# Four buffers for late ada columns, chunk ends one slot later, and layernorm and value evictions shared anew between ScalarE and VectorE

## What was changed

- The late ada columns go through four buffers instead of two; the buffers now lie at `o_T`, in memory that the convolution's UT takes later. Their first loads wait for the last x tile to be scaled and for the sixteen early columns, and GpSimd clears UT's edge in slot 45, after the late columns.
- ScalarE's squares and GpSimd's normalisation at a chunk's end stand three slots behind the end instead of two, and the `tail` piece eight instead of seven.
- The sixteen normalised tiles XN are written by ScalarE (scale RSL, bias NMR, which VectorE makes in one operation) over six slots, instead of by VectorE over four.
- In the `xt` pieces the identity of the second half (LZP[1]) is made by VectorE; the bank is free when VectorE's product is done instead of when ScalarE is done.
- The value banks with odd t are emptied by VectorE (`values_odd`) instead of by ScalarE.

```diff
--- before.py
+++ after.py
@@ -176,7 +176,7 @@
 
 
 SK = 2
-TAIL_LAG = 7
+TAIL_LAG = 8
 BUDGET = [6.1, 6.1, 6.9, 6.9, 6.9]
 LN_SLOTS = 11
 GAP_COST = 2
@@ -272,6 +272,7 @@
         ssA, tvA, rsA, ssB, tvB, rsB, ssC, tvC, rsC = [V(alloc(64), F32, 16) for _ in range(9)]
         MV = V(alloc(128), F32, 16, 2)
         BST = V(alloc(384), F32, 16, 6)
+        NMR = V(alloc(64), F32, 16)
         TVL = V(alloc(64), F32, 16)
         RSL = V(alloc(64), F32, 16)
         LGH = V(alloc(32), F32, 4)
@@ -352,7 +353,7 @@
         t4 = V(188.25 * KB, F32, 384, parts=4)
         hank = V(164.5 * KB, F32, 4, 256)
 
-        WAL = [V(o_AN + 8 * KB + i * 4096, F32, 1024) for i in range(2)]
+        WAL = [V(o_T + i * 4096, F32, 1024) for i in range(4)]
 
         WGA = [V((193 + 2 * i) * KB, BF16, 8, 128) for i in range(7)] + [V(145 * KB, BF16, 8, 128)]
         WOA = V(o_BW, BF16, 4, D)
@@ -383,7 +384,7 @@
         d_pk, d_cbc, d_lam, d_tab, d_scr, d_hank, d_cbb = [sem("d_" + n) for n in
                                                           ("pk", "cbc", "lam", "tab", "scr", "hank", "cbb")]
         d_wad = [sem("d_wad%d" % i) for i in range(8)]
-        d_wal = [sem("d_wal%d" % i) for i in range(2)]
+        d_wal = [sem("d_wal%d" % i) for i in range(4)]
         d_x = [sem("d_x%d" % i) for i in range(16)]
         d_wv, d_wglu, d_woc, d_woa, d_wout, d_fg = [sem("d_" + n) for n in ("wv", "wglu", "woc", "woa", "wout", "fg")]
         d_wqk = [sem("d_wqk%d" % i) for i in range(2)]
@@ -402,15 +403,15 @@
         p_ga, p_oa, p_x1 = sem("p_ga"), sem("p_oa"), sem("p_x1")
         p_fa, p_fu, p_fo = sem("p_fa"), sem("p_fu"), sem("p_fo")
 
-        a_k, a_ut = sem("a_k"), sem("a_ut")
+        a_k, a_ut, a_xn = sem("a_k"), sem("a_ut"), sem("a_xn")
         a_cth, a_cp1, a_lam, a_eb, a_sq1, a_v, a_p = (sem("a_cth"), sem("a_cp1"), sem("a_lam"), sem("a_eb"), sem("a_sq1"), sem("a_v"), sem("a_p"))
         a_q, a_tg, a_xz, a_cg, a_sqd, a_ta = (sem("a_q"), sem("a_tg"), sem("a_xz"), sem("a_cg"), sem("a_sqd"), sem("a_ta"))
         a_sq2, a_h2, a_tf, a_sqf = sem("a_sq2"), sem("a_h2"), sem("a_tf"), sem("a_sqf")
 
         v_id, v_c, v_ada, v_adl, v_rb, v_t4, v_lamt = [sem("v_" + n) for n in ("id", "c", "ada", "adl", "rb", "t4", "lamt")]
-        v_tv1, v_xs1, v_ht = [sem("v_" + n) for n in ("tv1", "xs1", "ht")]
-        v_q, v_u, v_cv, v_tvl, v_xn, v_u2, v_y, v_an = [sem("v_" + n) for n in (
-            "q", "u", "cv", "tvl", "xn", "u2", "y", "an")]
+        v_tv1, v_xs1, v_v, v_ht = [sem("v_" + n) for n in ("tv1", "xs1", "v", "ht")]
+        v_q, v_u, v_cv, v_tvl, v_nmr, v_u2, v_y, v_an = [sem("v_" + n) for n in (
+            "q", "u", "cv", "tvl", "nmr", "u2", "y", "an")]
         v_bm, v_oe, v_rr, v_woa, v_ya, v_gb, v_gt, v_x1 = [sem("v_" + n) for n in (
             "bm", "oe", "rr", "woa", "ya", "gb", "gt", "x1")]
         v_tv2, v_xs2, v_h2, v_act, v_fo, v_fx, v_tvf, v_ob = [sem("v_" + n) for n in (
@@ -423,7 +424,7 @@
         block = es.enter_context(nc.Block())
 
 
-        freed_by = {"q": (v_q, a_q), "k": (a_k,), "gg": (a_tg,), "gl": (v_u,), "ut": (a_ut,), "cv": (v_cv,), "xt": (a_xz,),
+        freed_by = {"q": (v_q, a_q), "k": (a_k,), "gg": (a_tg,), "gl": (v_u,), "ut": (a_ut,), "cv": (v_cv,), "xt": (v_u2,),
                     "cg": (a_cg,), "co": (v_y,), "tail": (v_an,), "n2": (a_h2,), "gt": (v_gt,)}
         count = {}
         NUM = {}
@@ -472,7 +473,7 @@
 
 
         STAT_SLOTS = [LN_SLOT + 1 + i for i in range(8)]
-        XN_SLOTS = [LN_SLOT + 9 + i for i in range(4)]
+        XN_SLOTS = [LN_SLOT + 9 + i for i in range(6)]
 
         def w_tile(s_):
 
@@ -517,12 +518,13 @@
                 x_load(t)
             e.dma_start(out=CBB, in_=bass.AP(cb_d.tensor, 0, [[0, 128], [1, 512]])).then_inc(d_cbb, 16)
             for j in range(32):
-                if j >= 2:
-                    q.wait_ge(v_adl, j - 1)
+                if j >= 4:
+                    q.wait_ge(v_adl, j - 3)
                 else:
-                    q.wait_ge(v_xs1, 4)
+                    q.wait_ge(v_xs1, NT)
+                    q.wait_ge(v_ada, 16)
                 m = 16 + j
-                e.dma_start(out=WAL[j % 2], in_=wadaT_d[m * 128:(m + 1) * 128, :]).then_inc(d_wal[j % 2], 16)
+                e.dma_start(out=WAL[j % 4], in_=wadaT_d[m * 128:(m + 1) * 128, :]).then_inc(d_wal[j % 4], 16)
 
             for t in range(NT):
                 if t == 0:
@@ -589,9 +591,6 @@
                 if t == 11:
                     qk_load(1)
 
-            g.wait_ge(v_xs1, NT)
-            g.inc(e.memset(UT[:, :, 0:2], 0.0), g_z)
-
             def norm2_power(t):
                 g.wait_ge(v_tv2, t + 1)
                 half_power(rsB[:, t:t + 1], tvB[:, t:t + 1], 1, g_rs2)
@@ -604,8 +603,6 @@
                 g.wait_ge(d_w2[n % 2], 16 * (n // 2 + 1))
                 if n == 0:
                     g.wait_ge(p_v, NT)
-                if n == 8:
-                    g.wait_ge(v_adl, 33)
                 if n in BW_PREV:
                     g.wait_ge(p_f, NUM[("cv", BW_PREV[n], 0)] + 1)
                 w = W2[n % 2]
@@ -616,7 +613,8 @@
                     g.own()
                     w2_load(n + 2)
 
-            g.wait_ge(a_v, NT)
+            g.wait_ge(a_v, NT // 2)
+            g.wait_ge(v_v, NT // 2)
             for n in range(2):
                 w2_load(n)
             nband = 0
@@ -625,6 +623,10 @@
                     h = 2 if s_ == 20 else 3
                     g.wait_ge(p_f, NUM[("k", h - 2, 3)] + 1)
                     qk_load(h)
+                if s_ == 45:
+
+                    g.wait_ge(v_adl, 33)
+                    g.inc(e.memset(UT[:, :, 0:2], 0.0), g_z)
                 if nband < 10 and s_ == (10 + 4 * nband if nband < 8 else 30 + 2 * nband):
                     bands(nband)
                     nband += 1
@@ -644,8 +646,8 @@
                     g.own()
                     g.inc(e.tensor_tensor(out=oe[:, 0, :, 0:128], in0=oe[:, 0, :, 0:128], in1=oe[:, 1, :, 0:128],
                                           op=ALU.add), g_dd)
-                if s_ - 2 in ENDS:
-                    k = CH[ENDS[s_ - 2]]
+                if s_ - 3 in ENDS:
+                    k = CH[ENDS[s_ - 3]]
                     g.wait_ge(a_sqd, k + 1)
                     g.inc(e.tensor_scalar(out=TVQ[k % 3], in0=SSQ[k % 3], scalar1=1.0 / 128, scalar2=EPS, op0=ALU.mult,
                                           op1=ALU.add))
@@ -745,7 +747,7 @@
                 pe.wait_ge(v_ht, t // 4 + 1)
                 pe.wait_ge(d_wv, 16)
                 if t >= 4:
-                    pe.wait_ge(a_v, t - 3)
+                    pe.wait_ge(v_v if t % 2 else a_v, t // 2 - 1)
                 for kc in range(8):
                     i = e.matmul(bank(t % 4), lhsT=HT[:, kc, t * 128:(t + 1) * 128], rhs=WV[:, kc, :],
                                  start=(kc == 0), stop=(kc == 7))
@@ -764,7 +766,8 @@
             def scores(s_):
                 h, c, m = STEPS[s_]
                 if s_ < 2:
-                    pe.wait_ge(a_v, NT)
+                    pe.wait_ge(a_v, NT // 2)
+                    pe.wait_ge(v_v, NT // 2)
                 if m == 0 and c == 0:
                     pe.wait_ge(v_q, 4 * h + 4)
                     pe.wait_ge(a_q, 4 * h + 4)
@@ -849,7 +852,7 @@
                                          rhs=BW(a)[:, gi, sh, :], start=(gi == 0 and sh == 0), stop=(sh == 2),
                                          skip_group_check=True)
                 elif kind == "xt":
-                    pe.wait_ge(v_xn, 8 * a + 8)
+                    pe.wait_ge(a_xn, 8 * a + 8)
                     pb = bank_bf(fbank(key)).rearrange("p (a b) -> p a b", b=128)
                     for n in range(8):
                         i = e.transpose(out=pb[:, n, :], in_=XN[8 * a + n][:, b, :],
@@ -1020,8 +1023,9 @@
                 if t == 3:
                     a_.wait_ge(p_eb, 1)
                     a_.inc(e.activation(out=EB.rearrange("p a b -> p (a b)"), in_=ps[:, 6 * 512:8 * 512], func=AF.Exp), a_eb)
-                a_.wait_ge(p_v, t + 1)
-                a_.inc(e.copy(out=VA[:, t, :, 0:128], in_=bank(t % 4).rearrange("p (h v) -> p h v", v=128)), a_v)
+                if t % 2 == 0:
+                    a_.wait_ge(p_v, t + 1)
+                    a_.inc(e.copy(out=VA[:, t, :, 0:128], in_=bank(t % 4).rearrange("p (h v) -> p h v", v=128)), a_v)
                 if t % 4 == 3:
                     evict("q", 0, t // 4)
                     evict("k", 0, t // 4)
@@ -1071,8 +1075,9 @@
 
                         pb = spread(bank_bf(fbank(key))[:, half * 64:half * 64 + 1], (1, 64), (128, 8))
                         a_.inc(e.activation(out=LTH[n % 2].rearrange("p (a b) -> p a b", b=8), in_=pb, func=AF.Tanh,
-                                            bias=LBH[:, b:b + 1], scale=LGH[:, b:b + 1]))
-                        a_.inc(e.activation(out=LZP[n % 2].rearrange("p (a b) -> p a b", b=8), in_=pb, func=AF.Identity, bias=LBH[:, b:b + 1],
```

(47 more changed lines are left out.)

## The program it belongs to

```python
ada = silu(c) @ w_ada + b_ada
sh1, sc1, gt1, sh2, sc2, gt2 = split(ada, 6)              # 8 columns of 128 each
h = rmsnorm(x, norm1_g) * (1.0 + sc1) + sh1
q, k, v, glu, gates = split(h @ w_in)
a = diff_attention(q, k, v, lam, rel_bias)                # 4 heads, softmax 1 - lam * softmax 2
a = (rmsnorm(a, attn_sub_g) * (1.0 - lam_init)) @ w_o_attn
u = u_lin * sigmoid(u_gate)                               # from glu
u = causal_depthwise_conv(u, conv_w, conv_b)              # 31 taps, 512 channels
u = silu(layernorm(u, conv_ln_g, conv_ln_b))
cv = u @ w_o_conv + b_o_conv
x = x + gt1 * ((sigmoid(g_attn) * a + sigmoid(g_conv) * cv) @ w_out)
h2 = rmsnorm(x, norm2_g) * (1.0 + sc2) + sh2
x = x + gt2 * ((silu(fg) * fu) @ w_ffn_out)               # fg, fu = split(h2 @ w_ffn_in)
out = rmsnorm(x, final_g)
```

## Where the time went without the edit

| | before |
|---|---|
| median of 3 runs | 1149.98 us (1149.66 to 1151.96) |
| the profiled execution | 1149.65 us |
| its span, slowest core | 1147.9 us (cores 1141.5 to 1147.9) |
| TensorE matmul busy (PE) | 1011.3 us, 88% |
| VectorE busy (DVE) | 600.5 us, 52% |
| ScalarE busy (ACT) | 405.3 us, 35% |
| GpSimd busy (POOL) | 254.8 us, 22% |
| chain that ended last, by engine | PE 74%; DMA 6%; DVE 6%; issue 5%; ACT 4%; POOL 3% |

### Profiler output for the unedited kernel

One profiled execution on the slowest core, in us unless ns is written; L12 is line 12 of the kernel. 1 busy time (PEld: TensorE's weight loads), 2 busy tenths in 40 slices (PEclk: granted clock), 3 DMA queues, 4 the chain that ended last, 5 costly groups with the idle time before them and its releaser, 6 DMA issues.

```text
span 1147.9 us, 18822 instructions; the slowest of 8 cores (1141.5 to 1147.9 us)
## 1 busy us (share of the span) xinstructions
PE 1011.3 (88%) x6538; PEld 585.0 (51%) x6538; DVE 600.5 (52%) x1115; ACT 405.3 (35%) x692; POOL 254.8 (22%) x337
## 2 busy tenths in 40 slices
PE   0179988888876799999999899999999999999996
PEld 0144555555634354554444434444598744444885
DVE  6443776753585435445677653443454344444345
ACT  0366554456567556552233221111111022222012
POOL 2111584685551225321001010000000000001000
PEclk9999999899998899999999999999999999999999
DMA  8992355420130011608000654446432044547702
GB/s 260 277 243 49 118 154 161 127 71 12 25 55 1 11 20 18 103 1 204 35 1 1 174 98 75 79 81 120 94 59 52 1 111 92 110 106 133 129 38 111
DMA packets 23960, 103.55 MB, mean 90 GB/s; under 512 B 2839, under 2 KB 3900, under 8 KB 19388
## 3 DMA queue, kind: packets, MB, share of 16 engines
q0 software_dynamic: 8688, 49.81, 25.0%
q1 hardware_dynamic: 15180, 52.54, 14.2%
HBM read 142.18 MB, written 8.39 MB: 131 GB/s over the span
## 4 chain that ended last, share of the span: by engine, by line
PE 74%; DMA 6%; DVE 6%; issue 5%; ACT 4%; POOL 3%; SPq 1%; DVEq 0%; POOLq 0%; ACTq 0%
PE ps L979 13%; PE ps L965 13%; PE ps L969 13%; PE ps L894 5%; PE ps L861 4%; PE ps L921 4%; PE ps L802 4%; PE ps L828 3%; DMA mem<-w_adaT 3%; DMA mem<-x 3%; PE ps L868 2%; PE ps L750 2%; PE ps L899 2%; PE ps L834 2%; PE ps L776 2%
## 5 line engine op out<-in xcount | busy, mean ns | idle before, releaser
L1162 DVE SCALAR_TENSOR_TENSOR mem<-mem,ps 128x512 f32<-128x512 f32 (+1 forms) x224 | 154.0, 688 | 208.5 <-ACT mem L1142 147.1
L965 PE MATMUL ps<-mem 128*128 128x512 bf16 x704 | 166.3, 379 | 2.5 <-DVE mem L1165 2.5
L969 PE MATMUL ps<-mem 128*128 128x512 bf16 x704 | 166.3, 379 | 0.0
L979 PE MATMUL ps<-mem 128*128 128x256 bf16 x1408 | 155.3, 273 | 2.1 <-DVE mem L1162 2.1
L1038 ACT ACTIVATE mem<-ps 128x1024 bf16<-128x1024 f32 x112 | 113.9, 1024 | 103.0 <-PE ps L778 102.1
L1142 ACT ACTIVATE mem<-ps 128x512 f32<-128x512 f32 x88 | 52.6, 598 | 276.0 <-PE ps L965 276.0
L979 PEld LDWEIGHTS ps<-mem 128*128 128x128 bf16 x1408 | 137.3, 98 | 18.8 <-issue 3.0
L567 POOL TENSOR_TENSOR mem<-mem 128x1 f32<-128x1 f32 (+2 forms) x81 | 58.4, 721 | 316.3 <-DVE mem L1159 309.1
L965 PEld LDWEIGHTS ps<-mem 128*128 128x128 bf16 x704 | 68.7, 98 | 86.1 <-issue 3.7
L969 PEld LDWEIGHTS ps<-mem 128*128 128x128 bf16 x704 | 68.9, 98 | 83.1
L1165 DVE TENSOR_TENSOR mem<-mem 128x512 bf16<-128x512 bf16 (+5 forms) x194 | 96.4, 511 | 27.9 <-ACT mem L1041 11.8
(11 more groups left out here) (105 smaller groups left out, 1204.9 us busy)
## 6 DMA issues: line engine op xcount, KB each, us to landing
mem<-w_adaT SPq DMA_DIRECT2D x48, 512.0 KB, 4.3
mem<-w_ffn_in POOLq DMA_DIRECT2D x22, 1024.0 KB, 8.3
mem<-x SPq DMA_DIRECT2D x32, 512.0 KB, 13.5
mem<-w_ffn_out POOLq DMA_DIRECT2D x8, 1408.0 KB, 15.6
out<-mem SPq DMA_DIRECT2D x16, 512.0 KB, 2.8
mem<-w_gate POOLq DMA_DIRECT2D x16, 256.0 KB, 9.9
mem<-w_qk POOLq DMA_DIRECT2D x4, 512.0 KB, 9.2
mem<-w_glu POOLq DMA_DIRECT2D x1, 2048.0 KB, 23.2
```

What stands on the lines that cost most here:

```text
L965: i = e.matmul(bank(b), lhsT=w[:, kc, fi * 128:(fi + 1) * 128], rhs=H2[:, kc, tcx * 512:(tcx + 1) * 512], start=(kc == 0), stop=(kc == 7))
L969: i = e.matmul(bank(b + 1), lhsT=w[:, kc, 256 + fi * 128:384 + fi * 128], rhs=H2[:, kc, tcx * 512:(tcx + 1) * 512], start=(kc == 0), stop= ...
L979: i = e.matmul(bank(fo % 6)[:, 0:256], lhsT=ACTT[:, f, t * 128:(t + 1) * 128], rhs=WO[WO_AT[4 * hf + nq]][:, f, :], start=(f == 0), stop=( ...
L1162: return v.inc(e.scalar_tensor_tensor(out=out, in0=in0, scalar=sc, in1=in1, op0=op0, op1=op1), done)
```

## On the chip

New time over old: 1.0066, so slower.

The kernel became slower: a median of 1159.35 us against 1150.97 us before, ratio 1.0066, 95% interval 1.0035 to 1.0096. The medians in this text are as measured, and some hold executions in which the cores of one die ran slower; every ratio, and the two times given for the kernel with two buffers, are of undisturbed executions alone.

What follows compares the result with a forecast made beforehand. It took TensorE, ScalarE and VectorE to walk one list in slots, so a helper's stall soon becomes idle TensorE. Terms -5 -4 +0 +0 = -9 us gave 1141.0 us, between 1132 and 1150.

Steps and rivals of the forecast that it cites:

- The gain of the ada buffers and the later chunk ends: Ada stage and chunk ends: 5 us of VectorE's 9.0 us and 4 us of ScalarE's 24.0 us waits removed, partly overlapping.
- The layernorm stage: Layernorm stage: sixteen normalisations (9.5 us) replace eight identities (6.4 us) on ScalarE, mostly where it has room; counted 0.
- a way in which it would end slower: Ada, chunk-end waits slack; first transposes delayed 9.5 us against 6.4 won; 1 us lost in value stage: about 1154 us; slower 0.08.
- The value banks: Value stage: TensorE already full, so eight evictions moved to VectorE gain about nothing; perhaps 1 us lost at the query eviction.

## Afterwards

### Why the prediction was wrong: the layernorm share costs 10 us in its stage, not 0

The forecast was 1141.0 us, 9 us faster than before; the kernel took 1159.35 us, 1.0066 times the time before (1.0035 to 1.0096). The main cause is the new share of the layernorm work between ScalarE and VectorE. With that share alone put back the kernel took 0.9992 times the time before (0.9980 to 1.0004), and the stage from the last convolution piece to the last transposed tile (slots 72 to 92 of the 144 attention slots), 81.5 us before and 92.6 us after, took 82.4 us.

**The gain of the ada buffers and the later chunk ends (forecast 5 + 4 us).** The mechanism was right and the size too large: 6.0 us between the first attention slot and slot 72. It isn't a sum. With four buffers and the chunk ends put back 0.2 us were won, with two buffers and later chunk ends 2.0 us, with both 6.0 us: either wait holds back the same slots, and the one that is left ends last. The forecast called the two terms partly overlapping and still added them whole. It also took the gain at slot 72 for the gain at the end. With the layernorm share put back the kernel is 7.0 us quicker than before between slots 0 and 72, but 0.6 us slower in the first stage, 0.8 us from slot 72 to 92, 1.4 us from there to slot 143, and 1.2 us from there to the end. That leaves 3.0 us on the mean span of the profiled executions, and in time nothing that the interval (0.9980 to 1.0004) resolves. So even with the layernorm stage at the forecast's 0 the 9 us would have been missed. The 1.4 us go away when the chunk ends are put back (127.0 us between slots 92 and 143, as before).

**The layernorm stage (forecast 0).** This step failed. It set 9.5 us of new activations (sixteen normalisations) against 6.4 us of activations taken away (eight identities) and said that most of the new ones fit in room that ScalarE has ahead of its tanh and identity pairs. The stage took 10.2 us more with the new share than with it put back. Three things were missed.

- *Where they stand in the engine's order.* ScalarE reached the first normalisation 5.90 us before its bias was there, with an exponential and a query eviction that TensorE needed behind it; TensorE stood for 6.27 us, and ScalarE then had normalisations in front of the exponentials that followed. VectorE, which made these tiles before, also started late and also held back half of that eviction, so TensorE stood there for 4.6 us before the change and 5.2 us with the tiles put back: the wait grew, and was not new. Slots 80 to 84 took 15.7 us before and 19.2 us after. With the normalisations starting one slot later, and no other change, they took 15.4 us, but more was lost behind them, and the stage was 2.9 us shorter.
- *What they cost.* A normalisation took 806 ns on ScalarE and began 0.70 to 0.72 us after the one before it, 0.91 us in the first group; the forecast took 595 ns from an activation with a constant scale. A nearer row stood beside it: activations of the same size with scale and bias read from columns, as the normalisation has them, took 801 and 805 ns. On VectorE a normalisation began 0.54 us after the one before, in the mean. Sixteen of them put back on VectorE alone made the stage 7.7 us shorter.
- *What the activations taken away gave.* Eight identities left ScalarE, where the pairs ran one activation every 0.66 us, so 5.3 us of its time and not 6.4. But TensorE needs the bank, and this is now free after ScalarE's identity, VectorE's product (0.69 us), VectorE's identity (0.81 us) and a second product, one behind the other, instead of after ScalarE's last identity. Pieces that followed each other closely came 2.33 us apart instead of 2.64, so 0.3 us each was won, and more lost at the bank: TensorE waited 15.5 us for free banks in this stretch, and 11.6 us with the identities alone put back. The stage was then 3.5 us shorter. Here the stages are the evidence: by time alone (1.0056, 1.0041 to 1.0071) this part can't be told from zero.

The forecast also named a way in which it would end slower: the waits are slack, and the normalisations delay the transposes by 9.5 us against 6.4 won, 1154 us. It had the right stage, but the waits were no slack up to slot 72, though little of their gain was left at the end, and the removed activations gave a loss and not 6.4 us. The measured time lies above even this.

**The value banks (forecast: nothing, perhaps 1 us lost).** TensorE was full in that stretch before and after (19.74 and 19.37 of 20 us). The first exponential came between 116.8 and 117.8 us in the changed kernel and the six made from it, and at 116.6 us in the kernel before; each is one execution. So between 0.2 and 1.2 us were lost, as the step had it.

**The clock.** Where TensorE waits in this stage it also slows down: from 340 to 360 us its granted clock was 0.76 before and 0.67 after, a mixture of its levels of 2.4 and 1.2 GHz. After 5.69 us of idle time four matmuls of 512 columns took 1.87 us and the next group began 1.66 us after them, against 1.03 and 0.86 us for a group of the same form at full clock. Up to the return to about full speed TensorE's work behind its waits of 6.27 and 5.69 us took 3.1 and 4.9 us; at full clock the same groups would take about 1.7 and 2.5 us, an estimate from such groups in the same trace. Between slots 84 and 92 the granted clock was 0.80 before, 0.69 after and 0.76 with the layernorm share put back (slowest core of each). The clock falls behind the waits and makes each of them dearer; how much of the stage's loss it is alone, no run separates. The Trainium skill, "TensorE: Matmul & The Clock Gate", section "Wait — 56ns, not 53.3ns?", has 426.7 ns and 215.7 ns from one such matmul to the next at the two levels; this trace has 0.415 and 0.215 us (1.66 and 0.86 over four), which agrees at the full clock and is close at the half.

**A price that could be had beforehand.** VectorE's product in this chain took 0.69 us for 512 columns. The Trainium skill, "VectorE: DVE Perf Modes", section "The TRN2 errata — SBUF-src ops pay a fixed extra latency per instruction", gives 691 ns for a two-input addition in fp32 at 512; the trace agrees, though the output here is bf16. Two of them and the 0.81 us identity between them, 2.2 us of work, are the chain from the end of ScalarE's identity to the free bank.

### What to carry to other kernels

When work moves from one engine to another, ask first what stands behind it in the new engine's order and what it waits for there; a sum of busy times says nothing about a wait of 5.9 us that holds an exponential. Compare it with the wait that was there before (here 4.6 us against 6.3), since that much of it isn't a price of the move. Ask next which instruction frees the buffer that the critical engine needs: work that is split between two engines but runs one after another makes that instruction later, however much the first engine saves. Two waits that hold the same slots are worth their sum only together (here 0.2, 2.0, and 6.0 us), and a gain in an early stage has to be followed to the end.

### What had not been expected of the hardware

The same normalisation of 128x512 fp32 to bf16 in SBUF took 806 ns on ScalarE (797 to 821) and a median of 538 ns on VectorE (528 to 856); in a row they began 0.75 us (0.70 to 0.91) and 0.54 us (0.45 to 0.76) apart. The activation from PSUM with a constant scale, at 595 ns for the same number of elements, was no price for it; those with scale and bias from columns, at 774 to 805 ns, were near it. Which difference between them makes the time no run separates.
